# Hybrid encoder block: feed-forward weights by chunks, the first block's norm inside the last merge block, branch matmuls through four banks

**Profiler page.** The page is one execution under the profiler, slowest core; times in us unless marked ns, Lnnn a source line. Parts: engine busy times, 40 slices in busy tenths (PEclk is TensorE's granted clock), DMA queues, the critical chain, the costliest instruction groups (busy, mean ns, idle before and its releaser), DMA issues.

```text
span 2030.5 us, 30816 instructions; the slowest of 8 cores (2018.5 to 2030.5 us)
## 1 busy us (share of the span) xinstructions
PE 1872.5 (92%) x10280; PEld 909.2 (45%) x10280; DVE 928.7 (46%) x1548; ACT 684.1 (34%) x1178; POOL 371.3 (18%) x404
## 2 busy tenths in 40 slices
PE   5989898879888888999987989999999999999998
PEld 3656444435445443333333434444444444444443
DVE  4776588738777742555552213232322322222222
ACT  3644488757787652000001112121121212121111
POOL 1000233315454432232332000000000000000000
PEclk9999789889999999999998989999999999999999
DMA  8424323474454448555479932020202112020201
GB/s 214 165 96 126 67 88 108 128 168 135 138 163 137 127 132 218 177 197 193 144 177 200 175 75 83 32 84 11 94 32 73 53 42 84 21 93 12 83 1 52
DMA packets 99496, 223.24 MB, mean 110 GB/s; under 512 B 22928, under 2 KB 58256, under 8 KB 92688
## 3 DMA queue, kind: packets, MB, share of 16 engines
q1 hardware_dynamic: 66320, 169.36, 25.0%
q0 software_dynamic: 24480, 28.84, 10.0%
q10 hardware_dynamic: 8544, 23.07, 3.2%
HBM read 174.07 MB, written 76.01 MB: 123 GB/s over the span
## 4 chain that ended last, share of the span: by engine, by line
PE 72%; DVE 8%; issue 7%; DMA 6%; ACT 4%; another core or an unknown queue 1%; DVEq 1%; POOL 0%; SPq 0%; ACTq 0%; POOLq 0%
PE psum L710 15%; PE psum L696 15%; PE psum L691 15%; PE psum L567 9%; PE psum L643 5%; PE psum L631 3%; DVE arena L1103 2%; DMA arena<-w_fu 2%; PE psum L384 2%; DVE arena L1258 2%; PE psum L617 1%; DMA arena<-w_out 1%; PE psum L356 1%; PE psum L524 1%; DMA tabs<-arena 1%
## 5 line engine op out<-in xcount | busy, mean ns | idle before, releaser
L691 PE MATMUL psum<-arena 128*128 128x512 bf16 x1408 | 335.3, 381 | 14.5 <-DMA arena<-w_fu 14.5
L696 PE MATMUL psum<-arena 128*128 128x512 bf16 x1408 | 335.2, 381 | 0.0
L1305 DVE TENSOR_TENSOR arena<-psum,arena 128x512 bf16<-128x512 f32 x176 | 121.7, 691 | 443.0 <-PE psum L696 431.6
L710 PE MATMUL psum<-arena 128*128 128x512 bf16 x1408 | 308.7, 381 | 9.8 <-DMA arena<-w_fd 9.8
L913 ACT ACTIVATE arena<-psum 128x512 f32<-128x512 f32 x176 | 104.9, 596 | 469.4 <-PE psum L691 469.4
L567 PE MATMUL psum<-arena 128*128 128x512 bf16 x1024 | 238.3, 386 | 22.4 <-ACT arena L848 17.7
L710 PEld LDWEIGHTS psum<-arena 128*128 128x128 bf16 x1408 | 138.2, 98 | 178.9 <-issue 14.7
L691 PEld LDWEIGHTS psum<-arena 128*128 128x128 bf16 x1408 | 136.7, 98 | 175.6 <-issue 17.9
L696 PEld LDWEIGHTS psum<-arena 128*128 128x128 bf16 x1408 | 138.7, 98 | 168.9 <-issue 5.1
L1417 POOL TENSOR_SCALAR arena<-arena 128x1 f32<-128x1 f32 x64 | 12.2, 190 | 908.1 <-ACT arena L921 551.4
L567 PEld LDWEIGHTS psum<-arena 128*128 128x128 bf16 x1024 | 99.5, 99 | 141.2 <-issue 39.1
(11 more groups left out here) (135 smaller groups left out, 2313.2 us busy)
## 6 DMA issues: line engine op xcount, KB each, us to landing
arena<-x SPq DMA_DIRECT2D x64, 512.0 KB, 4.1
arena<-x2s SPq DMA_DIRECT2D x64, 512.0 KB, 4.5
tabs<-arena SPq DMA_DIRECT2D x16, 1024.0 KB, 4.1
arena<-tabs SPq DMA_DIRECT2D x32, 512.0 KB
sgs<-arena ACTq DMA_DIRECT2D x16, 1024.0 KB, 5.3
arena<-sgs SPq DMA_DIRECT2D x16, 1024.0 KB, 7.0
x2s<-arena SPq DMA_DIRECT2D x32, 512.0 KB, 4.9
y<-arena SPq DMA_DIRECT2D x32, 512.0 KB, 2.6
```

Of the source, the lines that this page charges most:

```text
L691: ins = PE.matmul(bank(mo % 2), lhsT=wfg[:, k, ms], rhs=hh[:, k, :], start=k == 0, stop=k == 7)
L696: ins = PE.matmul(bank(2 + mo % 2), lhsT=wfu[:, k, ms], rhs=hh[:, k, :], start=k == 0, stop=k == 7)
L710: ins = PE.matmul(bank(4 + half), lhsT=aT[:, mo, sub * 128:(sub + 1) * 128], rhs=wfd[:, mo, half * 512:(half + 1) * 512], start=mo == 0, s ...
L1305: DV.tensor_tensor(out=aT[:, mo, :], in0=bank(2 + mo % 2), in1=sgf[mo % 2], op=ALU.mult).then_inc(aT_done, 1)
```

**Old kernel.**

- time, median of 3 runs: 2047.79 us (2042.54 to 2252.55)
- profiled execution, its own time: 2031.59 us
- its span: 2030.5 us
- spans of the 8 cores: 2018.5 to 2030.5 us
- TensorE busy: 1872.5 us (92%)
- VectorE busy: 928.7 us (46%)
- ScalarE busy: 684.1 us (34%)
- GpSimd busy: 371.3 us (18%)
- product with the gates (L1258, VectorE): x128, 692 ns each
- sum to `mgT` (L1400, GpSimd): x64, 1265 ns each
- TensorE idle before L710 (down), for `w_fd`: 9.8 us
- TensorE idle before L691 (gate), for `w_fu`: 14.5 us
- granted clock 1000 to 1030 us, 1050 to 1075 us, 1160 to 1180 us: 1.00, 0.77, 0.71

**Reference program.**

```python
def rmsnorm(x, g):
    xf = x.astype(jnp.float32)
    xf = xf * lax.rsqrt(jnp.mean(xf * xf, axis=-1, keepdims=True) + RMS_EPS)
    return (xf * g.astype(jnp.float32)).astype(x.dtype)

# x: (8, 4096, 1024) float32; D_FF = 2816
...
        h = rmsnorm(x, norm1_g[layer])
        proj = h @ w_in[layer]
...
        attn = windowed_gqa(q, k, v, attn_sink[layer]).astype(x.dtype)
        ssm = bidirectional_s5(u, ssm_lambda_re[layer], ssm_lambda_im[layer], ssm_log_dt[layer],
...
        merged = (jax.nn.sigmoid(g_attn) * (attn @ w_attn_branch[layer])
                  + jax.nn.sigmoid(g_ssm) * (ssm @ w_ssm_branch[layer]))
        x = x + merged @ w_out[layer]
        h2 = rmsnorm(x, norm2_g[layer])
        x = x + (jax.nn.silu(h2 @ w_ffn_gate[layer]) * (h2 @ w_ffn_up[layer])) @ w_ffn_down[layer]
    return rmsnorm(x, norm_f_g)
```

**Patch.** The gate and up weights are held in six buffers of 4 tiles (the last of 2) each, and the first of them, in another place, is fetched when GpSimd comes to merge block 2. The other five are fetched after the last sum of the merge. The branch matmuls of the merge rotate through PSUM banks 6, 7, 0, 1. The first feed-forward block's norm loads its tiles of `x2` during the last two merge blocks into two buffers, and its scaling, transposes and evacuations stand between the branch groups of the last block, the fourth behind the first output group.

```diff
--- before.py
+++ after.py
@@ -215,8 +215,10 @@
 
         FB = 512
         NF = L // FB
-        wfg = view(R1, [8, DFF])
-        wfu = view(R1 + 45056, [8, DFF])
+        CH = [(c, min(4, NMF - c)) for c in range(0, NMF, 4)]
+        gu_at = [R1 + 73728] + [R1 + c * 16384 for c in range(len(CH) - 1)]
+        wfg = [view(o, [8, w * 128]) for o, (_, w) in zip(gu_at, CH)]
+        wfu = [view(o + w * 2048, [8, w * 128]) for o, (_, w) in zip(gu_at, CH)]
         wfd = view(R1 + 90112, [NMF, 1024])
         W2 = R1 + 135168
         assert W2 >= R4
@@ -225,7 +227,9 @@
         junk = view(W2 + 38912, [1024])
         gft = view(0, [1024], F32)
         sgf = [view(6720 + 512, [FB], F32), sgf1]
-        CH = [(c, min(4, NMF - c)) for c in range(0, NMF, 4)]
+
+        nb = [view(R4 + 36864, [1024], F32), view(0, [1024], F32)]
+        xnb, junkb = view(XS_OFF + 16384, [1024]), view(R4 + 45056, [1024])
 
 
         c_in, cb_in = sem("c_in"), sem("cb_in")
@@ -272,7 +276,7 @@
 
         gf_in = sem("gf_in")
         wgu_in, wfd_in = [[sem("%s%d" % (w, k)) for k in range(len(CH))] for w in ("wgu_in", "wfd_in")]
-        nx_in = [sem("nx_in%d" % k) for k in range(4)]
+        nx_in = [sem("nx_in%d" % k) for k in range(3)]
         rx_in = [sem("rx_in%d" % k) for k in range(3)]
         sqn_done, rmn_done, rsn_done, xnn_done, nh_set = sem("sqn_done"), sem("rmn_done"), sem("rsn_done"), sem("xnn_done"), sem("nh_set")
         ntr_done, h2T_done = sem("ntr_done"), sem("h2T_done")
@@ -285,7 +289,7 @@
             return xnA[t % 2]
 
         def nslot(j):
-            return xs4[j if j < 4 else 0]
+            return nb[j % 2] if j < 4 else xs4[0]
 
         def norm_act(t):
             xn = xn_buf(t)
@@ -624,13 +628,15 @@
             for mo in range(8):
                 for br in range(2):
                     q = (n * 8 + mo) * 2 + br
-                    if q >= 2:
-                        PE.wait_ge(t12_done, q - 1)
+                    if q >= 4:
+                        PE.wait_ge(t12_done, q - 3)
                     wbr, src = (wab, attnT) if br == 0 else (wsb, yT)
                     for ki in range(4):
-                        ins = PE.matmul(bank(6 + br), lhsT=wbr[:, ki, mo * 128:(mo + 1) * 128], rhs=src[:, ki, cs],
+                        ins = PE.matmul(bank((6, 7, 0, 1)[q % 4]), lhsT=wbr[:, ki, mo * 128:(mo + 1) * 128], rhs=src[:, ki, cs],
                                         start=ki == 0, stop=ki == 3)
                     ins.then_inc(br_done, 1)
+                if n == NM - 1 and mo in (3, 5, 7):
+                    pe_ffn_tr(mo // 2 - 1)
 
         def pe_wout(n, sub):
             for half in range(2):
@@ -659,10 +665,8 @@
                     pe_glu(n + 1)
                 for sub in range(4):
                     pe_wout(n, sub)
-                    if n == NM - 1:
-                        if sub == 0:
-                            PE.wait_ge(t12_done, 128)
-                        pe_ffn_tr(sub)
+                    if n == NM - 1 and sub == 0:
+                        pe_ffn_tr(3)
                 if n + 1 < NM:
                     pe_branch(n + 1)
 
@@ -670,30 +674,31 @@
             PE.wait_ge(xnn_done, j + 1)
             if j >= 2:
                 PE.wait_ge(h2T_done, j - 1)
-            pb = bankb(6 + j % 2)
+            pb, xn = bankb((2 if j < 4 else 6) + j % 2), xnb if j < 4 else xn0
             for k in range(8):
-                ins = PE.transpose(pb[:, k * 128:(k + 1) * 128], xn0[:, k * 128:(k + 1) * 128], ident_b)
+                ins = PE.transpose(pb[:, k * 128:(k + 1) * 128], xn[:, k * 128:(k + 1) * 128], ident_b)
             ins.then_inc(ntr_done, 1)
 
         def pe_ffn():
             PE.wait_ge(x2_done, 64)
+            PE.wait_ge(t12_done, 128)
             for n in range(NF):
                 PE.wait_ge(h2T_done, 4 * (n + 1))
                 hh = h2T[n % 2]
                 for mo in range(NMF):
                     q = n * NMF + mo
-                    ms = slice(mo * 128, (mo + 1) * 128)
+                    ms = slice(mo % 4 * 128, (mo % 4 + 1) * 128)
                     if n == 0 and mo % 4 == 0:
                         PE.wait_ge(wgu_in[mo // 4], 32)
                     if q >= 2:
                         PE.wait_ge(sgf_done, q - 1)
                     for k in range(8):
-                        ins = PE.matmul(bank(mo % 2), lhsT=wfg[:, k, ms], rhs=hh[:, k, :], start=k == 0, stop=k == 7)
+                        ins = PE.matmul(bank(mo % 2), lhsT=wfg[mo // 4][:, k, ms], rhs=hh[:, k, :], start=k == 0, stop=k == 7)
                     ins.then_inc(fg_done, 1)
                     if q >= 2:
                         PE.wait_ge(aT_done, q - 1)
                     for k in range(8):
-                        ins = PE.matmul(bank(2 + mo % 2), lhsT=wfu[:, k, ms], rhs=hh[:, k, :], start=k == 0, stop=k == 7)
+                        ins = PE.matmul(bank(2 + mo % 2), lhsT=wfu[mo // 4][:, k, ms], rhs=hh[:, k, :], start=k == 0, stop=k == 7)
                     ins.then_inc(fu_done, 1)
                     if n + 1 < NF and mo in (5, 9, 13, 17):
                         pe_ffn_tr(4 * (n + 1) + mo // 4 - 1)
@@ -897,10 +902,13 @@
 
         def act_ffn():
             def square_n(j):
-                A.wait_ge(nx_in[j if j < 4 else 0], 16 if j < 4 else 16 * (j - 2))
-                if j >= 1:
+                A.wait_ge(nx_in[j % 2 if j < 4 else 2], 16 * (j // 2 + 1) if j < 4 else 16 * (j - 3))
+                if j < 4:
+                    if j >= 1:
+                        A.wait_ge(sqn_done, j)
+                else:
                     A.wait_ge(ntr_done, j)
-                A.activation(out=xn0, in_=nslot(j), func=AF.Square, accum_out=ssb[:, 32 + j:33 + j]).then_inc(sqn_done, 1)
+                A.activation(out=junkb if j < 4 else xn0, in_=nslot(j), func=AF.Square, accum_out=ssb[:, 32 + j:33 + j]).then_inc(sqn_done, 1)
 
             for j in range(4):
                 square_n(j)
@@ -1255,7 +1263,12 @@
                         DV.wait_ge(br_done, q + 1)
                         if q >= 4:
                             DV.wait_ge(mg_done, q // 2 - 1)
-                        DV.tensor_tensor(out=t12[q % 4], in0=bank(6 + br), in1=sgi[n % 2][br][:, mo, :], op=ALU.mult).then_inc(t12_done, 1)
+                        DV.tensor_tensor(out=t12[q % 4], in0=bank((6, 7, 0, 1)[q % 4]), in1=sgi[n % 2][br][:, mo, :],
+                                         op=ALU.mult).then_inc(t12_done, 1)
+                    if n == NM - 1 and mo in (2, 4, 6):
+                        dve_scale_n(mo // 2 - 1)
+                    if n == NM - 1 and mo in (3, 5, 7):
+                        dve_evac_n(mo // 2 - 1)
 
             def resid(n, sub):
                 i = n * 4 + sub
@@ -1271,17 +1284,19 @@
                 if n + 1 < NM:
                     yg(n + 1)
                 for sub in range(4):
-                    if n == NM - 1:
-                        dve_scale_n(sub)
+                    if n == NM - 1 and sub == 0:
+                        dve_scale_n(3)
                     resid(n, sub)
-                    if n == NM - 1:
-                        dve_evac_n(sub)
+                    if n == NM - 1 and sub == 0:
+                        dve_evac_n(3)
                 if n + 1 < NM:
                     branch(n + 1)
 
         def dve_scale_n(j):
             DV.wait_ge(rsn_done, j + 1)
-            DV.tensor_scalar(out=xn0, in0=nslot(j), scalar1=rstd[:, 32 + j:33 + j], scalar2=None,
+            if 1 <= j < 4:
+                DV.wait_ge(ntr_done, j)
+            DV.tensor_scalar(out=xnb if j < 4 else xn0, in0=nslot(j), scalar1=rstd[:, 32 + j:33 + j], scalar2=None,
                              op0=ALU.mult).then_inc(xnn_done, 1)
 
         def dve_evac_n(j):
@@ -1290,7 +1305,7 @@
             if n >= 2:
                 DV.wait_ge(fu_done, NMF * (n - 1))
             DV.tensor_tensor(out=h2T[n % 2][:, :, sub * 128:(sub + 1) * 128],
-                             in0=bankb(6 + j % 2).rearrange("p (k c) -> p k c", k=8),
+                             in0=bankb((2 if j < 4 else 6) + j % 2).rearrange("p (k c) -> p k c", k=8),
                              in1=gT[1].unsqueeze(2).to_broadcast([128, 8, 128]), op=ALU.mult).then_inc(h2T_done, 1)
 
         def dve_ffn():
@@ -1391,39 +1406,38 @@
             PL.wait_ge(gate_done, 128)
             PL.wait_ge(sg_out[0], 16 * 8)
             load_w(wout_d, wout, wout_in)
+
+            def load_gu(c):
+                m0, w = CH[c]
+                for dst, src in ((wfg[c], wfg_d), (wfu[c], wfu_d)):
+                    PL.dma_start(out=dst, in_=src[:, m0 * 128:(m0 + w) * 128].rearrange("(k p) c -> p k c", p=128)).then_inc(wgu_in[c], 16)
+
+
+            def rms(col, sq, rm, rs, k):
+                PL.wait_ge(sq, k)
+                PL.tensor_scalar(out=rsb[:, col:col + 1], in0=ssb[:, col:col + 1], scalar1=1.0 / D, scalar2=EPS,
+                                 op0=ALU.mult, op1=ALU.add).then_inc(rm, 1)
+                PL.wait_ge(rm, k)
```

(83 more changed lines are left out.)

**Forecast.** TensorE bounds the kernel, except PSUM waits in the merge and weight loads from 1042 to 1180 us. 13 + 24 - 1 = 36 us less, from about 2046 us to 2010 us, range 1992 to 2032.

**Effect.** Run time went down by 1.2%.

The changed kernel took 2016.59 us (median of 4 runs, 2016.19 to 2024.96), the kernel before 2054.98 us with one more run of it. The ratio is 0.9875, 95% interval 0.9832 to 0.9918: about 26 us less.

A forecast was written before the change was run, and what follows sets the result against it.

The forecast's parts named there:

- Six merge blocks: Merge: four banks hide VectorE and GpSimd behind TensorE's 1.73 us; 2.5 us a block, six blocks give 15 us.
- The first block: First merge block: gives nothing, as the load of `w_out` ends the wait behind it.
- The last block: Last merge block: norm's VectorE work and third tile's wait for its scale take back the gain and some 2 us more.
- The loads rule behind the last sum: Behind the merge: loads keep ruling; TensorE's other savings become a longer wait for `w_fd`, 10 to 15 us instead of 9.8.
- The chunk: Weight-load stretch behind the merge: one gate and up chunk leaves it, at about 20 us each.
- The four loads of `x2`: Weight-load stretch behind the merge: these loads leave it too, some 4 us; with the chunk 24 us less.
- The fetch in the merge: Merge: the early chunk fetch meets DMA engines about half idle and costs 1 or 2 us at most.
- The strongest way to the other side: Fetch and early `x2` loads slow merge transfers, VectorE bounds the last block, `w_fd` waits eat savings: 2055 us; slower 0.03.

**Why the prediction was right, and where its sum was too large.**

The forecast was 36 us less, from a base of about 2046 us to 2010 us; measured were about 26 us less (17 to 34 by the interval), at 2016.59 us. That is inside its range of 1992 to 2032 and within 2% as it held likeliest. But the range allowed anything from 14 to 54 us less, and 36 us lies just outside the measured interval: the mechanism was right, and the sum was saved by the width of its range.

Main cause of the outcome: two things set the stretch from the merge to the first feed-forward block, TensorE's wait for PSUM in six merge blocks, and after the last merge sum the full DMA engines. The banks took 13.8 us from the first, and a chunk of weights (4 of the 22 tiles of gate and up) moved out of the second took 12 to 13 us. Everything else in the change adds up to about zero. The prediction had the last merge sum 13 us earlier, 24 us out of the stretch behind it, and 1 us lost by the fetch; measured were 9.1, 17.1 and 0 us. Stage by stage, means over eight cores:

- **Six merge blocks: right, 13.8 us against 15.** The claim was that four banks hide VectorE and GpSimd behind TensorE's 0.216 us a matmul. Six blocks took 201.2 us before and 187.4 us in every kernel with four banks, on every core. With the banks alone the whole was 15.2 us shorter: 13.8 us in these six blocks and 2.2 us in the last, less 0.7 us in the first.
- **The first block: right.** It ends with the load of `w_out`, and gave nothing: 29.9 us before, 30.6 us with the banks alone. The 1.1 us more after the change (31.0) is within its scatter; single cores lie between 28.8 and 36.5 us over all kernels.
- **The last block: right in kind, 1.6 us too small.** The claim was that the norm between the branch groups takes back the banks' gain and 2 us more, on VectorE and by the third tile of `x2`, which waits for its scale. From its last GLU matmul to its last merge sum it took 31.2 us before, 34.8 us after, and 29.0 us with the banks and the norm where it was: the norm costs it 5.7 us. In the trace the third tile of `x2` is loaded behind the `x2` stores of the block before, VectorE sits idle for 4.38 us until it can scale it, and the last sum, on which the loads of the other chunks wait, comes behind it.
- **The loads rule behind the last sum: right, and shown.** When TensorE was held back for 10.5 us before its first gate matmul, the time from the last merge sum to the last wait for `w_fd` stayed the same (119.3 us against 120.2). Its waits for `w_fd` shrank instead, from 12.1 to 6.4 us. So what TensorE saved there, its 6.4 us wait for the norm and most of its 14.5 us of waits for `w_fu`, was worth nothing in itself, as had been said. The forecast that it then waits 10 to 15 us for `w_fd` came true too (12.1 us), but these waits were 11.3 us before on the mean of the cores and hardly grew, for the stretch itself became 17 us shorter.
- **The chunk: mis-sized, 12 to 13 us and not 20.** This is the term that was furthest off. I divided the 84 us in which four chunks had landed by four. But in those 84 us the other queue's packets took 27.9% of the engines, 23 us, and the first chunk came 30.6 us after the first issue, the other three 17.8 us apart; a chunk that leaves takes only its own share with it. Without the early fetch the stretch took 133.3 us, with it 120.2 us; with the norm where it had been, 137.3 and 125.5 us. The DMA records come closer, though this is reckoned after the fact: 17.30 MB of weights took 86.6% of the engines in 139.5 us, which is 121 us or 7.0 us a MB, so 14.7 us for the chunk's 2.1 MB. In the merge, where it is now fetched, its packets took 44.1% of 31 us, 13.7 us.
- **The four loads of `x2`: right, 4 us.** With the norm moved but no early fetch the stretch took 133.3 us against 137.3 us; with the early fetch 120.2 against 125.5. That is what moving the norm gives, 4 to 5.3 us, and the last block pays 5.7 us for it. That it comes from the loads and not from TensorE's wait for the norm, which goes too, is the likeliest reading, since TensorE held back behind the output groups cost nothing; it was not tested by itself. By their own engine time (8.39 MB in 17.9% of 139.5 us, 3.0 us a MB) they would be worth 6.3 us. With the norm where it had been and the other two parts kept, the kernel took 2008.78 us (ratio 0.9852, 0.9817 to 0.9888), which can't be told from the change, and by stages within 1 us of it.
- **The fetch in the merge: 1 or 2 us allowed, nothing measured.** The six blocks took 187.4 us with it and without it. See the windows below.

The lines before on which the reading of the chunk rests: TensorE's two earlier waits for a chunk (start us, us; the loads were issued from 1042.13 us on, the fourth chunk was there at 1126.19 us), and the DMA queues from 1042 to 1126 us (packets, MB, share), core 3:

```profile
1072.68 3.57 PE L691 MATMUL psum<-arena 128*128 128x512 bf16 x8 [7.22 <-DMA arena<-w_fu]
1092.14 2.42 PE L691 MATMUL psum<-arena 128*128 128x512 bf16 x8 [3.71 <-DMA arena<-w_fu]
...
q0 software_dynamic: 8975, 9.06, 78.4%
q1 hardware_dynamic: 2160, 7.87, 27.9%
```

The sum as measured: 13.8, less 3.6 in the last block, less 1.1 in the first, and 17.1 behind the last merge sum (13.1 for the chunk and 4.0 for the loads of `x2`, or 11.8 and 5.3 when the norm's move is counted last) is 26.2 us. The strongest way to the other side, that the crowded DMA engines would slow the merge, did not come about. The engines were indeed crowded in the block of the fetch. The windows view of that block after (core 4; window, its length, busy time of TensorE, of its weight loads, of VectorE, ScalarE and GpSimd, granted clock, DMA share, GB/s; the second window is the next block, without a fetch):

```profile
861.00:892.00 31.00, 30.97 (x144) 13.83 (x143) 18.02 (x28) 2.12 (x5) 11.62 (x11) 1.00 0.94 221
892.00:923.00 31.00, 30.97 (x145) 13.87 (x143) 18.06 (x28) 2.31 (x4) 10.09 (x8) 1.00 0.63 205
```

The DMA share rises from 0.63 to 0.94, and TensorE is busy for 30.97 of 31 us in both. Two issues in the first of these windows (KB, us to landing), and the load queue's packets, MB and share:

```profile
q0 software_dynamic: 2080, 2.10, 44.1%
...
arena<-sgs SPq DMA_DIRECT2D x1, 1024.0 KB, 11.8
arena<-w_fg POOLq DMA_DIRECT2D x1, 1024.0 KB, 17.2
```

The gates' transfer took 11.8 us to land, against a median of 8.0 us in the later blocks of the same kernel and 6.6 us in this window before, but it is issued a block, 31 us, ahead of its use.

The Trainium skill, on its page "DMA: Bandwidth & Descriptors", section "Bandwidth", gives 6.15 us for a load of 1 MB from the GpSimd path, measured on one core with the other of its pair idle. That would be 12.3 us for the chunk's two of 1 MB as they land, an estimate from the page; the trace has 13.7 us and the runs without the early fetch 11.8 and 13.1 us, on eight cores and for loads that read float32 and write bf16. The section "Queues, rings and completion order" of the same page says that each DMA engine takes turns between queues, a packet at a time. This case agrees: loads of `x2` that land after 4.4 us over the whole kernel take 9.1 us (median of seven) while the weights are loaded, and they do not stand until the weights are done, whose loads of 1 MB take 41 us and more from issue to landing.

**What to carry to other kernels.**

When a stretch is bound by full DMA engines, price what leaves it by its own engine time (its MB at the share that its queue shows), not by the stretch divided by the number of loads. Take that price as an upper bound: here it says 14.7 and 6.3 us, and 11.8 to 13.1 and 4.0 to 5.3 us came. And give nothing for waits of the compute engine inside it: they come back as a longer wait for the last load. A fetch moved into a stage that has idle time on the DMA engines and a block of slack in its buffers cost nothing here. Work moved ahead of the event that starts the loads must be priced twice, once for what it takes out of the load stretch and once for how much later that stretch begins; here 4 to 5 us and 5.7 us.

**What the runs showed of the hardware.**

- Nearly full DMA engines slowed what shares them without stopping its consumer: in a merge block with the fetch in it the DMA share was 0.94 instead of 0.63 and the gates' transfer took 11.8 us instead of 8.0, and the six blocks took 187.4 us to within 0.1 us, on all eight cores, in the kernels with the fetch and without.
- The first matmuls after a long wait ran at half speed: a group of eight that started after 1.26 us of idle time took 1.89 us, after 3.54 us 2.33 us, and after 7.22, 11.27 or 13.48 us 3.57 us. The length alone does not settle it: with the norm in its old place a group took 3.54 us after a wait of 3.33 us. The granted clock while such a slow group ran was 0.50 (1072.7 to 1076.2 us before, and 1073.6 to 1077.0 us with TensorE held back), the lower of the two levels, 1.2 GHz, and 1.00 from 1076.5 to 1088 us before. Over stretches that hold a long wait it was 0.77 (1050 to 1075 us before) and 0.80 (1045 to 1073 us, TensorE held back), and 1.00 in merge blocks without one. Behind the last merge sum this cost nothing, since the loads were later still.
- The mean granted clock of a core lay between 0.948 and 0.978 in the four runs after the change, and its span between 1991.6 and 2023.9 us, a spread as large as what the change is worth: the scan's gate matmuls, which it leaves alone, took 16.3 us more on the profiled core after than on that before. The six merge blocks repeated to 0.1 us on every core; the stretch from the last merge sum to the last wait for `w_fd` differed by 1.6 to 6.5 us between the cores of one execution.
